# Two sums made by accumulating transfers, a longer lag in the far phase, and late weights loaded block by block

## What was changed

**Near phase.** `HBL` and `XL` are gone. GpSimd issues for each pair a transfer that reads h of the far phase from memory and adds it into `HF`, and for each tile one that reads x and adds it into `TY`, where its two sums stood. `TY` has five buffers; SyncE stores the output out of `TY`, one step later than before. VectorE's L1690 now waits for the landing of the first, SyncE's store for that of the second, L1681 for the store five tiles back.

**Far phase.** Everything from the convolution on is one step later against z: pair s - 7 is convolved, s - 8 gated, s - 11 scanned; the phase has one step more.

**Late weights.** `WOS` is one row block of 512 KB, loaded by GpSimd in blocks 1 to 8 of GLA's first pass and multiplied by VectorE behind L670 one block later; `WGP` is loaded in blocks 9 to 16, a slice each. `KK` has one buffer for its two, which gives the room.

```diff
@@ first stage, GpSimd
-                for dc in range(8):
-                    pool.dma_start(out=WOS[:, dc, :], in_=gwout_d[r0, :]).then_inc(*wo_in.tick(dc))
-                for dc in range(8):
-                    pool.dma_start(out=WGP[:, dc, :], in_=gwin_d[r0, 2048:3072]).then_inc(*wg_in.tick(dc))
@@ first stage, VectorE
-                            dve.wait_ge(*wo_in.at(7))
-                            for dc in range(8):
-                                dve.tensor_scalar(WOUT[:, dc, :], WOS[:, dc, :], GN[:, dc % 2:dc % 2 + 1], None, ALU.mult)
@@ GLA, first pass: SyncE, GpSimd, VectorE
-                        if ci == nt - 1 and i >= 3:
-                            sp.wait_ge(*ps[6].at(("kv", kvs(i - 3)[-1])))
-                        sp.dma_start_transpose(out=KK[(i - 1) % 2][:, ci], in_=QK[(i - 1) % 2][:, ci, 3].rearrange("p a b -> p (a b)")
+                        if ci == nt - 1 and i >= 2:
+                            sp.wait_ge(*ps[6].at(("kv", kvs(i - 2)[-1])))
+                        sp.dma_start_transpose(out=KK[:, ci], in_=QK[(i - 1) % 2][:, ci, 3].rearrange("p a b -> p (a b)")
@@
+                if 1 <= i < 9:
+                    r0 = slice((i - 1) * 128, i * 128)
+                    if i > 1:
+                        pool.wait_ge(*wt_ok.at(("wout", i - 2)))
+                    pool.dma_start(out=WOS, in_=gwout_d[r0, :]).then_inc(*wo_in.tick(i - 1))
+                elif 9 <= i < 17:
+                    r0 = slice((i - 9) * 128, (i - 8) * 128)
+                    pool.dma_start(out=WGP[:, i - 9, :], in_=gwin_d[r0, 2048:3072]).then_inc(*wg_in.tick(i - 9))
@@
+                if 2 <= i < 10:
+                    dve.wait_ge(*wo_in.at(i - 2))
+                    dve.tensor_scalar(WOUT[:, i - 2, :], WOS, GN[:, i % 2:i % 2 + 1], None, ALU.mult
+                                      ).then_inc(*wt_ok.tick(("wout", i - 2)))
@@ far phase, TensorE (the other engines shift in the same way)
-                for s in range(NU + 8):
-                    if 0 <= s - 6 < NU:
+                for s in range(NU + 9):
+                    if 0 <= s - 7 < NU:
...
-                        conv(s - 6, 0)
-                        conv(s - 6, 1)
+                        conv(s - 7, 0)
+                        conv(s - 7, 1)
...
-                    if 0 <= s - 7 < NU:
-                        gate(s - 7, 0)
+                    if 0 <= s - 8 < NU:
+                        gate(s - 8, 0)
@@ near phase, SyncE
-                    sp.dma_start(out=tp(HBL, u, 6), in_=hb_s[i - 1, p]).then_inc(*hl_in.tick(("n", u)))
...
-                    n = YAT.get(s - 2)
+                    n = YAT.get(s - 3)
...
-                        sp.wait_ge(*x1_ok.at(("n", n)))
-                        sp.dma_start(out=out_d[(4 * (i - 1) + tt) * 128:(4 * (i - 1) + tt + 1) * 128, :], in_=XL[n % 3]
+                        sp.wait_ge(*xl_in.at(("n", n)))
+                        sp.dma_start(out=out_d[(4 * (i - 1) + tt) * 128:(4 * (i - 1) + tt + 1) * 128, :], in_=TY[n % 5]
...
-                        loadx(n + 2)
@@ near phase, GpSimd
-                        pool.wait_ge(*xl_in.at(("n", n)))
-                        pool.tensor_tensor(XL[n % 3], TY[n % 2], XL[n % 3], ALU.add).then_inc(*x1_ok.tick(("n", n)))
+                        pool.dma_start(out=TY[n % 5], in_=x1n_s[4 * (i - 1) + tt], accum_op=ALU.add
+                                       ).then_inc(*xl_in.tick(("n", n)))
...
-                        pool.wait_ge(*hl_in.at(("n", u)))
-                        pool.tensor_tensor(tp(HF, u, 6), tp(HF, u, 6), tp(HBL, u, 6), ALU.add).then_inc(*sum_ok.tick(("n", u)))
+                        pool.dma_start(out=tp(HF, u, 6), in_=hb_s[u // 5 - 1, u % 5], accum_op=ALU.add
+                                       ).then_inc(*hl_in.tick(("n", u)))
@@ near phase, VectorE
-                        if n >= 2:
-                            dve.wait_ge(*x1_ok.at(("n", n - 2)))
-                        dve.scalar_tensor_tensor(TY[k], pair(2 * k), RSF[:, k], GP1, ALU.mult, ALU.mult
+                        if n >= 5:
+                            dve.wait_ge(*out_st.at(n - 5))
+                        dve.scalar_tensor_tensor(TY[n % 5], pair(2 * k), RSF[:, k], GP1, ALU.mult, ALU.mult
...
-                        dve.wait_ge(*sum_ok.at(("n", u)))
+                        dve.wait_ge(*hl_in.at(("n", u)))
```

More of the change, by code:

```diff
@@ L151, in _build @@
     GROW = sb(LA, "grow", [3])
+    GN = sb(LA, "gn", [2])
     w_in = sig("w_in", 1, 16)
+    wo_in = sig("wo_in", 1, 16)
+    wg_in = sig("wg_in", 1, 16)
+    wt_ok = sig("w_ready")
     c_in = sig("const_in", 8, 16)
@@ L315, in _build @@
     QK = [sb(LA, "qk%d" % i, [4, 4, 4, 128], BF16) for i in range(2)]
-    KK = [sb(LA, "kk%d" % i, [4, 4, 128], BF16) for i in range(2)]
+    KK = sb(LA, "kk", [4, 4, 128], BF16)
+    WOS = sb(LA, "wos", [D])
     VV = [sb(LA, "vv%d" % i, [4, D], BF16) for i in range(2)]
@@ L433, in _ @@
                     state16(m)
+            pool.wait_ge(*wg_in.at(7))
         @block.tensor
@@ L445, in state @@
                 for hd in range(4):
-                    mm = pe.matmul(PS[:, 3072 + hd * 256:3328 + hd * 256], KK[i % 2][:, ci, hd, :],
+                    mm = pe.matmul(PS[:, 3072 + hd * 256:3328 + hd * 256], KK[:, ci, hd, :],
                                    VV[i % 2][:, ci, hd * 256:(hd + 1) * 256], start=True, stop=True)
@@ L1102, in gbank @@
         def gbank(u, e):
-            return 6 if e and not near(min(u + 7, NU - 1) // 5) else 4
+            return 6 if e and not near(min(u + 8, NU - 1) // 5) else 4
         def tp(buf, u, n):
@@ L1114, in _ @@
                 sp.dma_start(out=CW, in_=lcwT_d).then_inc(*l_in.tick("cw"))
-                for s in range(NU + 11):
+                for s in range(NU + 12):
                     i, p = s // 5, s % 5
@@ L1148, in _ @@
                 pool.memset(HC, 0.0).then_inc(*halo_ok.tick("hc"))
-                for s in range(NU + 11):
+                for s in range(NU + 12):
                     i, p = s // 5, s % 5
-                    u = s - 6
+                    u = s - 7
                     if 0 <= u < NU:
@@ L1251, in _ @@
                 rel[7] = cc_ok.at(("hbi", 1))
[L1252 to L1254 removed]
+                for s in range(NU + 9):
+                    if 0 <= s - 7 < NU:
+                        if s == 7:
                             pe.wait_ge(*diag_ok.at(0))
[L1256 to L1257 removed]
+                        conv(s - 7, 0)
+                        conv(s - 7, 1)
                     if s < NU:
                         zin(s, 0)
[L1260 to L1261 removed]
+                    if 0 <= s - 8 < NU:
+                        gate(s - 8, 0)
                     if s < NU:
                         zin(s, 1)
[L1264 to L1265 removed]
+                    if 0 <= s - 8 < NU:
+                        gate(s - 8, 1)
                     if s < NU and near(s // 5):
@@ L1301, in tanhs @@
                                        scale=0.5).then_inc(*ta_ok.tick((u, e, g)))
-                for s in range(NU + 8):
-                    u = s - 7
+                for s in range(NU + 9):
+                    u = s - 8
                     if s < NU:
@@ L1322, in _ @@
                             act.activation(TG[:, e, :], bank(6 + e), AF.Tanh, scale=0.5).then_inc(*tg_ok.tick((s, e)))
-                    for g, p0, n, last in ((0, 0, 4, 9), (1, 4, 6, 12)):
+                    for g, p0, n, last in ((0, 0, 4, 10), (1, 4, 6, 13)):
                         i = (s - last) // 5
@@ L1428, in _build @@
         ZC16 = sb(st, "zc16f", [8, BLK], BF16)
-        HBL = sb(st, "hbl", [6, BLK])
         SGL = sb(st, "sglf", [6, BLK], BF16)
@@ L1432, in _build @@
         HG = [sb(st, "hg%d" % i, [NCT, BLK], BF16) for i in range(2)]
-        XL = [sb(st, "xl%d" % i, [D]) for i in range(3)]
-        TY = [sb(st, "tyf%d" % i, [D]) for i in range(2)]
+        TY = [sb(st, "tyf%d" % i, [D]) for i in range(5)]
         GP1 = sb(st, "gp1", [D])
@@ L1443, in _build @@
         z6_in = sig("z16_in", 4, 16)
-        hl_in = sig("x_in", 4, 16)
+        hl_in = sig("hsum_in", 4, 16)
         sl_in = sig("kk_in", 4, 16)
-        xl_in = sig("ht_in", 4, 16)
-        out_st = sig("out_store", 3, 16)
+        xl_in = sig("x1sum_in", 5, 16)
+        out_st = sig("out_store", 5, 16)
         z16_ok = sig("zc16_ready")
@@ L1467, in _build @@
         YAT = {ystep(n): n for n in range(len(YT))}
-        NS = 5 * NNB + 12
+        NS = 5 * NNB + 13
         def nw(i):
@@ L1514, in _ @@
                 loadz(2)
-                for n in range(2):
-                    loadx(n)
                 for s in range(NS):
```

33 lines of the change are left out of this document (7 added, 26 removed).

## The program it belongs to

```python
def rglru_scan(z, w_a, b_a, w_x, b_x, lam, h0):
    r = sigmoid(blockdiag(z, w_a) + b_a); i = sigmoid(blockdiag(z, w_x) + b_x)
    log_a = -LRU_C * r * softplus(-lam); a = exp(log_a)
    u = sqrt(-expm1(2.0 * log_a)) * (i * z)          # h_t = a_t h_{t-1} + u_t
    ...
z, g = split(modulate(rms_norm(x)) @ w_in)           # 1280 channels each
z = centred_dwconv(z, conv_w, conv_b)                # 4 taps along time
y = ((hf + flip(hb_rev)) * silu(g)) @ w_out
x = x + gt * rms_norm(y, norm_post)
```

## The kernel as it stood

| | us |
|---|---|
| median of 3 runs (3159.43 to 3211.09) | 3160.4 |
| the profiled execution, its own time | 3167.0 |
| its span on the slowest core (core 6) | 3165.2 |
| spans of the eight cores | 3122.9 to 3165.2 |
| first stage | 0 to 174 |
| GLA, first pass | 174 to 926 |
| GLA, second pass | 926 to 1690 |
| far phase | 1690 to 2637 |
| near phase | 2637 to 3165 |

### Profiler output for the unedited kernel

One profiled execution on the slowest core, in us unless ns is written; L12 is line 12 of the kernel. 1 busy time (PEld: TensorE's weight loads), 2 busy tenths in 40 slices (PEclk: granted clock), 3 DMA queues, 4 the chain that ended last, 5 costly groups with the idle time before them and its releaser, 6 DMA issues. The chain is left out here.

```text
span 3165.2 us, 43012 instructions; the slowest of 8 cores (3122.9 to 3165.2 us)
## 1 busy us (share of the span) xinstructions
PE 2398.3 (76%) x11064; PEld 1066.7 (34%) x11064; DVE 2166.3 (68%) x2795; ACT 1774.9 (56%) x2960; POOL 1179.5 (37%) x1140
## 2 busy tenths in 40 slices
PE   4769988888859679999886776789999962465655
PEld 0133333333325335555443332234444420122222
DVE  0137877777746446666754687878778793799996
ACT  0035565555535346666553666667677763876771
POOL 2002332322324345555553344432222231255656
PEclk8877889988979889999997998899999985587877
DMA  9745777667669999999983010102445337557664
GB/s 242 219 137 168 214 223 211 203 199 193 190 195 256 193 227 276 288 294 258 287 229 96 14 27 14 27 24 77 160 153 167 140 144 164 171 197 218 227 195 162
DMA packets 477318, 560.40 MB, mean 177 GB/s; under 512 B 301068, under 2 KB 311564, under 8 KB 477076
## 3 DMA queue, kind: packets, MB, share of 16 engines
q1 hardware_dynamic: 463000, 535.90, 58.4%
q0 software_dynamic: 14080, 21.76, 4.4%
HBM read 303.77 MB, written 202.26 MB: 160 GB/s over the span
## 5 line engine op out<-in xcount | busy, mean ns | idle before, releaser
L419 POOL TENSOR_TENSOR sbt<-sf,elb 128x1024 bf16<-128x1024 f32 x65 | 173.4, 2667 | 476.9 <-DVE sf L599 400.3
L903 PE MATMUL ps<-wout,ogt 128*128 128x512 bf16 x1056 | 265.6, 397 | 91.8 <-DMA ogt<-og 50.9
L1197 PE MATMUL ps<-hl,win 128*128 128x512 bf16 (+1 forms) x1360 | 317.1, 378 | 1.7 <-DVE hl L1337 1.7
L482 PE MATMUL ps<-ht,wq 128*128 128x512 bf16 (+1 forms) x1088 | 274.7, 418 | 47.5 <-DVE qk L657 47.5
L1159 POOL CAST zc<-zc 128x1024 bf16<-128x1024 f32 (+1 forms) x85 | 98.7, 1161 | 524.7 <-DVE zc L1376 494.9
L1588 PE MATMUL ps<-wo,hg 128*128 128x512 bf16 x640 | 186.9, 454 | 137.1 <-DVE hg L1690 79.7
L1229 PE MATMUL ps<-zh,diag 128*128 128x512 bf16 (+1 forms) x680 | 181.4, 415 | 126.5 <-POOL zh L1165 113.7
L865 PE MATMUL ps<-wgp,lh 128*128 128x512 bf16 x1056 | 242.6, 383 | 21.8 <-DMA lh<-h_s 21.8
L470 PE MATMUL ps<-wq,ht 128*128 128x512 bf16 x1056 | 251.9, 394 | 0.3 <-DVE qk L657 0.2
L1287 ACT CAST zh<-ps 128x512 bf16<-128x512 f32 (+1 forms) x170 | 97.1, 571 | 258.8 <-PE ps L1197 247.1
L618 DVE TENSOR_TENSOR_SCAN cb<-cm,eb 128x1024 f32<-128x1024 bf16 (+1 forms) x72 | 164.2, 2284 | 103.7 <-ACT eb L534 103.7
(11 more groups left out here) (153 smaller groups left out, 5466.5 us busy)
## 6 DMA issues: line engine op xcount, KB each, us to landing
lqk<-qk_s SPq DMA_DIRECT2D x66, 512.0 KB, 6.7
xt<-x SPq DMA_DIRECT2D x64, 512.0 KB, 5.6
qk_s<-qk SPq DMA_DIRECT2D x16, 2048.0 KB, 8.3
lx<-x SPq DMA_DIRECT2D x64, 512.0 KB, 7.5
aw<-ada_w SPq DMA_DIRECT2D x12, 2048.0 KB, 19.6
zc_s<-zc SPq DMA_DIRECT2D x40, 512.0 KB, 2.7
hb_s<-hb SPq DMA_DIRECT2D x40, 512.0 KB, 2.7
zcf<-zc_s SPq DMA_DIRECT2D x40, 512.0 KB, 4.9
```

The source lines that it names most:

```text
L419: pool.tensor_tensor(SBT[m % 2], SF, ELB[:, :, kid(m):kid(m) + 1].broadcast_to([128, 4, 256]), ALU.mult).then_inc(*sb_ok.tick(m))
L482: m = pe.matmul(bank(p + h2)[:, 0:nt * 128], WQ[:, dc, c0:c0 + 128], HT[i % 2][:, 0:nt, dc, :], start=dc == 0, stop=dc == 7)
L903: m = pe.matmul(bank(2 + hf), OGT[j % 2][:, vc, :], WOUT[:, vc, hf * 512:(hf + 1) * 512], start=vc == 0, stop=vc == 7)
L1197: m = pe.matmul(bank(e)[:, 0:N], WIN[:, dc, ct * 128:(ct + 1) * 128], hview(i)[:, dc, :], start=dc == 0, stop=dc == 7)
```

## Measured

New time over old: 0.9558, so faster.

The changed kernel takes 3025.0 us (median of 4) against 3166.1 (median of 4 of the kernel before, on the same chip). The ratio is 0.9558, 95% interval 0.9514 to 0.9602: 4.4% faster. The forecast was 3039.

What follows compares the result with a forecast made beforehand. Limits by stage: full DMA engines first, TensorE in the far phase's second half, VectorE in the near phase, stretched by GpSimd's sums. Terms -54 - 25 - 43 = -122 from 3167 gave 3045 profiled, 3039 us median; range 2990 to 3110.

Steps and rivals of the forecast that it cites:

- Near phase, -54: Near phase: accumulating transfers end GpSimd's hold on VectorE, -62 us, with +8 at the end; bounds -23 to -76.
- my 8.1 us in 54.1: Near phase: each block falls from 54.1 to 46 us, over 7.6 blocks, giving -62 us.
- the +8 for the end: Near phase's end: last tile goes out after a transfer, about +5 us, and the last HG pair +3.
- The latency of 8 us: Near phase: an accumulating transfer of h lands 8 us after issue, mostly hidden by about one step.
- 36 us a block, or 50 at double cost: Near phase: DMA engines' work per block if accumulating transfers cost the same as plain ones, or double.
- First stage, -25: First stage: sixteen weight transfers leave a full DMA queue, -25 us, bounds -12 and -35.
- GLA's first pass, 0: GLA's first pass: late weights' issues and casts fit into existing waits, 0 us, at most +16.
- Far phase, -43: Far phase: one step later, -40 first half, -8 second, +5 for emptying the pipeline; bounds -15 and -70.
- the three instructions that I took off the chain to the root: Far phase, first half: halo copies, conv and one input projection drop out, 5 us a block over 8 blocks.
- Rival 1: Near phase: waiting for the sum replaces contention at 12 us latency, block 54, median 3100 us; chance 0.15.
- Rival 2: Near phase: accumulating costs three times a plain load or lands after 16 us, median 3260 us; chance 0.10.
- rival 3: Far phase hands its wait on, first stage gives half: -15 - 12 instead of -68, median 3080 us; chance 0.17.

## Looking back

### Why the prediction was right, and where not

- **Near phase, -54 against -55.7.** The mechanism is the one forecast: clean durations of 1.22 and 0.75 us, the root wait 6.0 us a block inside the forecast 4.5 to 6.7. One reading was too simple: VectorE waits for what is left of GpSimd's sum, not "for the whole sum". The block came out at 47.4 instead of 46: 2.0 us for the landing of h and 1.0 for the norm factor, which I had counted as hidden "mostly". That the phase came out within 2 us is luck in part, for two terms missed by more and against each other. As means over eight cores, before to after: from the phase's start to the first long root 86.1 to 83.5, the seven blocks between the long roots 352.4 to 311.6, the drain behind the last 85.5 to 73.2. By my 8.1 us in 54.1 the seven blocks would have given 53; they gave 40.8, 6.4 to 7.2 each and the shorter first and last 4.4 and 2.2. By the same rate less the +8 for the end the drain would have given nothing; it gave 12.3. I had counted its two added latencies in full. The sums held VectorE in it too: its busy time fell from 57.9 to 35.4 us (columns as the earlier trace rows; the slowest core of each kernel):

```profile
3079.50:3165.20 85.70, 44.13 (x160) 17.43 (x160) 57.88 (x43) 11.68 (x17) 50.14 (x31) 0.74 0.49 167
...
2955.40:3027.90 72.50, 40.56 (x159) 16.38 (x157) 35.44 (x37) 11.72 (x18) 20.27 (x28) 0.78 0.82 200
```

  The latency of 8 us was measured as 8.3 (5.5 to 11.8). The Trainium skill, "DMA: Bandwidth & Descriptors", section "Anatomy of one DMA", gives what comes to an estimate of 3.2 us, by which the sum would have been wholly hidden; the measurement decides, and on this core no landing of h took less than 5.5 us.
- **DMA load.** I gave 36 us a block, or 50 at double cost. It is about the double: 2.8 against 1.4 to 1.6 us each, 0.96 x 47.4 = 45.5 us a block. The sentence that a share near 1.00 would prove me wrong was itself wrong. In the kernel with the near roots first the share over 204 us was 1.03, and the blocks in it were 38.5 to 43.0:

```profile
2662.00:2866.00 204.00, 143.12 (x590) 57.64 (x587) 177.68 (x191) 190.94 (x247) 70.50 (x84) 0.86 1.03 276
```

  So a share near 1.00 did not yet set the pace. A share above 1.00 also says that it is a sum of what the packets took and no strict measure of how full the engines are. The load was not free, though: the landings were long where it was high.
- **First stage, -25 against -26.7**, the sixth chunk's matmul in the place forecast (three quarters into the 29.67 us that begin at 56.36, so at 78.6; forecast near 78).
- **GLA's first pass, 0 against +4.6.** The sixteen issues and eight casts are not quite hidden. It takes the fourteen kernels to see it; the table's pair alone (+1.8) would not show it.
- **Far phase, -43 against -58.4: the mis-sized term.** On core 2, from root to root (before to after): from the phase's start to the first large root 120.7 to 112.2, the six blocks of the first half 329.3 to 292.9, seven of the second 392.2 to 379.9, the drain 110.4 to 110.1. So -8.5, -36.4, -12.3 and -0.3, where I had -40 for the first two, -8 and +5. Each of the three terms missed by 4 to 5 us. In the first half, five blocks before have 52.7, 55.0, 53.8, 56.5 and 54.9 us (mean 54.6, so the 53.8 of the earlier trace rows was a fair one), and they came out at 47.8: 6.8 us a block, where the three instructions that I took off the chain to the root were priced at 5. That is the step that was sized wrong; the root wait fell to 2.0 us a block and not to 4. In the second half, TensorE's, I had taken 8 us from its halo waits, and it gave 12.3. And I let the drain grow by a step of VectorE; it stayed. The filling became shorter. Why the second half, the drain and the filling go that way no run separates. The granted clock rose here as well (core 2, 0.90 over 1750 to 2107 us before, 0.94 over 1740 to 2060 after), and what that is worth is open too. What binds in the first half after the change is VectorE under GpSimd's squares, as the new wait for L1380 shows, and the root right behind it: relieving the first alone gave 8 us, both 48.
- **The rivals.** Rival 1 (waiting for the sum instead of contention) is there at 2 us a block, not at 11; even 3 us of writes behind each issue did not bring it. Rival 2 needed 13.4 us of latency, and the largest landing of h was 11.8; accumulating cost twice a plain load, not three times. Of rival 3, the hand-over of the far phase's wait to the cast did not come: GpSimd's cast waits for VectorE, and TensorE not for the cast. Nor did the first stage give half.

### What to carry to other kernels

In this kernel a sum of GpSimd beside a stage that VectorE bounds held each VectorE product with two inputs in SBUF until the sum was over. Give such a sum to a transfer that accumulates, or to ScalarE, but allow the 8 to 12 us that its landing took under full queues, and about twice the queue time of a load. In an engine that works in order, a wait placed too early can cost more than the latency it was to hide (51 us here against 18): put first what is ready first, and look at who stands behind. When an edit that frees an engine moves nothing, read the waits again before undoing it: the second bound (here the root's place) may give nothing alone either, and both together 48 us.

### What the runs showed of the hardware

- An accumulating transfer of 512 KB takes 2.8 us of the 16 DMA engines, a plain one 1.4 to 1.6; its issue takes GpSimd 0.96 us on the mean against 0.64 for the plain one. Accumulating adds 1.5 to 1.8 us to the landing; 260 instead of 220 GB/s on the queues came with 3 us more, for plain loads too.
- VectorE's products with two inputs in SBUF wait until a GpSimd instruction that reads SBUF has ended (+2.48 and +2.63 beside 2.63 and 2.64 us; +1.22 where the GpSimd sum was half over); a write of 3.08 us adds nothing to the two-input products, though the 0.17 us copies of the carry took 0.61 in the mean beside it.
